# Feed-forward on the unnormalised residual, with the inverse root multiplied into gate and value, and its last output by halves of the tokens

### Which function is being tuned?

```python
def rms_norm_2(x, gain):
    xf = x.astype(jnp.float32)
    y = xf * lax.rsqrt(jnp.mean(xf * xf, axis=-1, keepdims=True) + EPS)
    return (y * gain.astype(jnp.float32)).astype(x.dtype)
...
        mix = jnp.concatenate([lru_o, gla_o], axis=-1) @ w_out[l]
        x = x + mix

        h = rms_norm_2(x, norm2[l])
        gate, up = jnp.split(h @ w_ffn_in[l], 2, axis=-1)
        x = x + (jax.nn.silu(gate) * up) @ w_ffn_out[l]
    return rms_norm_2(x, final_norm)
```

### What does the change do?

- Blocks of the feed-forward's operand are the residual times the norm weight; the inverse root, spread over all partitions and copied to `TOKENS`, is multiplied into gate and value after the products.
- The blocks are made and split during the output projection, and the feed-forward's first products take them in the order `BLOCKS`. Token sums and the spread stand among the products of round 0.
- The low part of the output weight is written in place of the raw weight (131.5 KB) in all rounds but the last, whose raw weight has another place.
- Output pieces in round 1 stand 2, 3, 3, 0 behind the four groups of products, in place of 2, 2, 2, 2.
- The last output (rounds 20 and 21 together) is computed for tokens 512 to 1023 first, then for tokens 0 to 511, with three single banks in turn; squares, sums, transposes, scaling and stores follow by halves too.

The diff, cut to its core:

```diff
     def pe_second_out():
         for f, t in enumerate(S_OUT):
-            pe_tile(t, HM, LM, made=(lambda k: m_low.at(2, k)) if f == 0 else None)
-        pe_stay_awake(8, 4)
-        pe_token_sums(3, 4, LAST.sq)
-        pe_stay_awake(5, 5)
-        pe_spread(3, LAST)
-        pe_stay_awake(13, 0)
+            if f < DT - 1:
+                pe_tile(t, HM, LM, made=(lambda k: m_low.at(2, k)) if f == 0 else None)
+        for k in range(DT):
+            last = pe_feature(t, k, HM, LM)
+            if k % 2 and k < DT - 1:
+                last.then_inc(*out_freed.up("mix", k))
...
+                for k in BLOCKS[:-1]:
+                    act_block_high(k)
...
             dve_residual(t, f, at=LAST)
+            dve_block(f)
             dve_add_square(3, f, LAST.sq)
+        for k in BLOCKS[:4]:
+            dve_block_low(k)
         dve_last_residual(t, at=LAST)
+        dve_block(DT - 1)
+        for k in BLOCKS[4:6]:
+            dve_block_low(k)
         for h in range(2):
             dve_add_last_square(3, h, LAST.sq)
+        for k in BLOCKS[6:]:
+            dve_block_low(k)
         dve.wait_ge(*tok_summed.at(3))
...
-    OW = place("OW", 131.5, [P, DM])
+    OW = [place("OW0", 131.5, [P, DM]), place("OW1", 63, [P, DM])]
     A_OW = [[place(f"{n}{i}", kb, [P, SEQ], F32R) for n, kb in zip(("AH", "AL", "OWH", "OWL"), kbs)]
-            for i, kbs in enumerate(((115, 127.5, 135.5, 139.5), (51, 55, 59, 63)))]
+            for i, kbs in enumerate(((115, 127.5, 135.5, 131.5), (39, 47, 55, 63)))]
+    TOKENS = place("TOKENS", 139.5, [P, SEQ])
...
         sp_pair(0)
         for j in range(NPAIR):
             if j:
-                sp_pair(j)
+                if j + 1 < NPAIR:
+                    sp_pair(j + 1)
+                sp.wait_ge(*(y_done.at(j - 1, DT - 1) if j < NPAIR - 1 else ws_used.at(at_use(j, M5))))
                 sp.wait_ge(*ow_low.at(j - 1))
             else:
                 sp.wait_ge(*w_used.at(S_OUT[-1]))
-            sp.dma_start(OW[:, :], d["w_ffn_out_2"][0][rows(j), :]).then_inc(*ow_loaded.landed(j))
+            sp.dma_start(out_weight(j), d["w_ffn_out_2"][0][rows(j), :]).then_inc(*ow_loaded.landed(j))
+            if j == 0:
+                sp_pair(1)
...
     def dve_block(f):
         c, i = divmod(f, HK)
-        dve.scalar_tensor_tensor(RAW[c][:, :, i, :], LAST.x[:, f, :].rearrange("p (n t) -> p n t", n=2), col["norm2"][:, f:f + 1],
-                                 ps[:, 6:8, :], ALU.mult, ALU.mult).then_inc(*b_raw.up(f))
+        dve.wait_ge(*ev_dve.at(S_OUT[f]))
+        dve.tensor_scalar(RAW[c][:, :, i, :], LAST.x[:, f, :].rearrange("p (n t) -> p n t", n=2), col["norm2"][:, f:f + 1],
+                          None, ALU.mult).then_inc(*b_raw.up(f))
...
-        elif k == 0:
-            pe.wait_ge(*(product_made.at(j - 1, 1) if g else silu_made.at(j - 1)))
+        if k == 0:
+            pe.wait_ge(*(m_added.at(j - 1, "value" if g else "gate") if j else ev_dve.at(S_OUT[DT - 2:][(S_OUT[0] + g) % 2])))
...
     def pe_ffn():
-        for k in range(DT - 2):
-            for g in range(2):
-                pe_plain(0, g, k)
-        for g in range(2):
-            for k in range(DT - 2, DT):
-                pe_plain(0, g, k)
+        for i in range(0, DT, 2):
+            for g in (range(2) if i else (S_OUT[0] % 2, (S_OUT[0] + 1) % 2)):
+                for k in BLOCKS[i:i + 2]:
+                    pe_plain(0, g, k)
+            if i == 2:
+                pe_token_sums(3, 4, LAST.sq)
+            elif i == 4:
+                pe_spread(3, LAST)
         for j in range(1, NPLAIN):
-            for o in range(4):
+            for o, ys in enumerate((range(2), range(2, 5), range(5, DT), ())):
                 for k in range(HK * (o % 2), HK * (o % 2 + 1)):
                     pe_plain(j, o // 2, k)
-                pe_y(j - 1, 2 * o)
-                pe_y(j - 1, 2 * o + 1)
+                for n in ys:
+                    pe_y(j - 1, n)
...
+    def act_inverse_by_token():
+        act.wait_ge(*spread_turned.at(3))
+        act.activation(TOKENS[:, :], pair(6), ACT.Copy).then_inc(*scale_copied.up("tokens"))
 
     def act_silu(j):
-        act.wait_ge(*ws_used.at(at_use(j, 1)))
-        if j:
-            act.wait_ge(*product_made.at(j - 1, 1))
-        act.activation(CG[:, :], pair(0), ACT.Silu).then_inc(*silu_made.up(j))
+        act.wait_ge(*m_added.at(j, "gate"))
+        act.activation(CG[:, :], CG[:, :], ACT.Silu).then_inc(*silu_made.up(j))
 
     def act_silu_half(j, h):
-        act.wait_ge(*m_added.at(j, "3+5" if h else "gate"))
+        act.wait_ge(*m_added.at(j, "scaled gate", h))
         act.activation(CG[:, halves(h)], CG[:, halves(h)], ACT.Silu).then_inc(*silu_made.up(j, h))
...
             dve_add(j, "3+5", M5, CG[:, N2], CG[:, N2], bank[BANK[M5]], copied=(M5, 0))
+            dve_by_token(j, CG, "gate", 1, "3+5")
...
             dve_add(j, "value", M1, CU[:, N2], CU[:, N2], bank[BANK[M1]], waits=("3-2+6",))
+            dve_by_token(j, CU, "value", 0, "2+4")
+            dve_by_token(j, CU, "value", 1, "value")
             dve_product(j, 1)
         elif o == M7:
             dve_add(j, "gate", M7, CG[:, N1], CG[:, N1], bank[BANK[M7]], waits=("1+4-5",))
+            dve_by_token(j, CG, "gate", 0, "gate")
             dve_a_low(j, 1)
             dve_product(j, 0)
             dve_a_low(j, 0)
 
+    def dve_by_token(j, values, name, h, made):
+
+        dve.wait_ge(*m_added.at(j, made))
+        dve.tensor_tensor(values[:, halves(h)], values[:, halves(h)], TOKENS[:, halves(h)], ALU.mult).then_inc(
+            *m_added.up(j, "scaled " + name, h))
+
+    def dve_plain(j, g, name, values):
+
+        if g == 0 and j == 0:
+            dve.wait_ge(*scale_copied.at("tokens"))
+        elif g == 0:
+            dve.wait_ge(*product_made.at(j - 1, 1))
+        dve.wait_ge(*ws_used.at(at_use(j, 2 * g + 1)))
+        dve.tensor_tensor(values[:, :], pair(2 * g), TOKENS[:, :], ALU.mult).then_inc(*m_added.up(j, name))
+
     def dve_product(j, h):
         if j < NPLAIN:
             dve.wait_ge(*silu_made.at(j))
-            dve.wait_ge(*ws_used.at(at_use(j, 3)))
-            dve.tensor_tensor(CU[:, halves(h)], ps[:, 2 + h, :], CG[:, halves(h)], ALU.mult).then_inc(*product_made.up(j, h))
+            dve.wait_ge(*m_added.at(j, "value"))
         else:
             dve.wait_ge(*silu_made.at(j, h))
-            dve.wait_ge(*m_added.at(j, ("2+4", "value")[h]))
-            dve.tensor_tensor(CU[:, halves(h)], CU[:, halves(h)], CG[:, halves(h)], ALU.mult).then_inc(*product_made.up(j, h))
+            dve.wait_ge(*m_added.at(j, "scaled value", h))
+        dve.tensor_tensor(CU[:, halves(h)], CU[:, halves(h)], CG[:, halves(h)], ALU.mult).then_inc(*product_made.up(j, h))
...
-    PAIRS = (0, 2, 6, 4)
+    PAIRS = (0, 2, 4, 6, 0, 2, 0, 2)
+    ORDER = [(n, h) for h in (1, 0) for n in range(DT)]
+    NBANK, SUMS = 3, 7
...
+    def pe_last_start(i):
+        n, h = ORDER[i]
+        pe.wait_ge(*(y_added.at(LAST_Y, *ORDER[i - NBANK]) if i >= NBANK else y_added.at(LAST_Y - 1, DT - 1)))
+        pe_last_pair(LAST_Y, n, h, last=False)
+
+    def pe_last_out(i):
+        n, h = ORDER[i]
+        if i >= NBANK:
+            pe_last_start(i)
+        pe_last_pair(LAST_Y + 1, n, h, first=False).then_inc(*y_done.up(LAST_Y, n, h))
...
     def pe_end():
-        pe.wait_ge(*y_added.at(LAST_Y, DT - 2))
-        pe_stay_awake(10, 5)
-        for t in range(2):
+        for i in range(NBANK):
+            pe_last_start(i)
+        for n in range(DT):
+            pe_last_out(n)
+            if n >= 2:
+                for t in (4, 5):
+                    pe_end_turn(t, n - 2)
+        for n in range(DT):
+            pe_last_out(DT + n)
+            if n == 0:
+                for t in (4, 5):
+                    pe_end_turn(t, DT - 2)
+            elif n == 1:
+                pe_half_sums(1)
+                for t in (4, 5):
+                    pe_end_turn(t, DT - 1).then_inc(*out_turned.up(t))
+            elif n in (4, 5):
+                pe_whole_turn(n + 2, out_scaled(n))
+        for t in (0, 1):
+            pe.wait_ge(*out_scaled(t + 6))
+            for f in range(DT - 1):
+                pe_end_turn(t, f)
+        pe_half_sums(0)
+        for t in (0, 1):
             pe_end_turn(t, DT - 1).then_inc(*out_turned.up(t))
-        pe_token_sums(4, 4, LAST.sq, by_halves=False)
-        for t in range(2, TT):
-            if t == 2:
-                pe.wait_ge(*y_added.at(LAST_Y, DT - 1))
-            elif t == 3:
-                pe.wait_ge(*ms_made.at(4))
-            else:
-                pe.wait_ge(*out_scaled(t - 4))
-            for f in range(DT):
-                last = pe_end_turn(t, f)
-            last.then_inc(*out_turned.up(t))
+        pe_whole_turn(2, y_added.at(LAST_Y, DT - 1, 0))
+        pe_whole_turn(3, ms_made.at(4, 0))
...
     def dve_end():
-        dve_add_square(4, DT - 1, LAST.sq)
-        dve.wait_ge(*tok_summed.at(4))
```

(224 more changed lines are left out.)

### Where does the old version spend its time?

One profiled execution on the slowest core, in us unless ns is written; L12 is line 12 of the kernel. 1 busy time (PEld: TensorE's weight loads), 2 busy tenths in 40 slices (PEclk: granted clock), 3 DMA queues, 4 the chain that ended last, 5 costly groups with the idle time before them and its releaser, 6 DMA issues.

```text
span 2327.3 us, 29639 instructions
## 1 busy us (share of the span) xinstructions
PE 2258.5 (97%) x11342; PEld 1795.0 (77%) x11342; DVE 1410.2 (61%) x1784; ACT 1045.0 (45%) x1644; POOL 985.5 (42%) x674
## 2 busy tenths in 40 slices
PE   5999999999999999999999999999999999999998
PEld 5888755478888888866688677888878888888887
DVE  6256678668885275268845663442876666666665
ACT  5323265488883264357734562222333333333334
POOL 1111188546652138853122121122365555665551
PEclk9999999999999999999999999999999999999999
DMA  8255300010003133220031311132111111111111
GB/s 318 78 154 161 118 1 5 5 34 1 1 1 118 37 130 109 73 73 11 34 103 43 126 37 37 37 118 64 28 54 55 55 55 55 54 46 47 55 55 73
DMA packets 156385, 154.74 MB, mean 66 GB/s; under 512 B 12550, under 2 KB 141620, under 8 KB 154324
## 3 DMA queue, kind: packets, MB, share of 16 engines
q1 hardware_dynamic: 156244, 152.84, 21.1%
HBM read 128.05 MB, written 20.97 MB: 64 GB/s over the span
## 4 chain that ended last, share of the span: by engine, by line
PE 84%; ACT 5%; DVE 4%; issue 3%; POOL 2%; DMA 1%; SPq 0%; ACTq 0%; DVEq 0%; POOLq 0%
PE ps L256 29%; PE ps L3219 15%; PE ps L3236 9%; PE ps L1946 6%; PE ps L1366 3%; PE ps L1377 2%; PE ps L1165 2%; PE ps L2256 2%; PE ps L2239 2%; PE ps L2225 2%; PE ps L1188 2%; PE ps L1175 1%; PE ps L1348 1%; POOL WSL L3136 1%; ACT B_PR L1249 1%
## 5 line engine op out<-in xcount | busy, mean ns | idle before, releaser
L243 POOL TENSOR_TENSOR WL<-WR,WH 128x1024 fp32r<-128x1024 f32 (+2 forms) x71 | 163.9, 2309 | 656.2 <-ACT WH L238 656.0
L256 PE MATMUL ps<-HH,WH 128*128 128x512 f32 (+2 forms) x880 | 279.8, 399 | 0.4 <-issue 0.3
L256 PE MATMUL ps<-HL,WH 128*128 128x512 f32 (+2 forms) x880 | 273.6, 392 | 0.0
L256 PE MATMUL ps<-HH,WL 128*128 128x512 f32 x848 | 263.2, 392 | 0.0
L3449 DVE TENSOR_TENSOR XF<-ps,XF 128x1024 f32<-128x1024 f32 x168 | 201.6, 1220 | 32.5 <-PE ps L3236 25.9
L3219 PE MATMUL ps<-HC,WSH 128*128 128x512 f32 x640 | 197.1, 389 | 0.0
L256 PEld LDWEIGHTS ps<-HL,WH 128*128 128x128 f32 (+2 forms) x880 | 164.0, 186 | 37.7
L256 PEld LDWEIGHTS ps<-HH,WH 128*128 128x128 f32 (+2 forms) x880 | 160.2, 187 | 38.1 <-issue 5.3
L256 PEld LDWEIGHTS ps<-HH,WL 128*128 128x128 f32 x848 | 160.5, 189 | 34.2
L3136 POOL TENSOR_TENSOR WSL<-WSR,WSH 128x512 fp32r<-128x512 f32 x100 | 131.4, 1314 | 107.5 <-ACT WSH L3130 107.5
L3130 ACT ACTIVATE WSH<-WSR 128x512 fp32r<-128x512 f32 x100 | 62.9, 629 | 218.2 <-POOL WSR L3118 218.2
(11 more groups left out here) (460 smaller groups left out, 5309.6 us busy)
## 6 DMA issues: line engine op xcount, KB each, us to landing
WS<-in_w_ffn_in SPq DMA_DIRECT2D x44, 512.0 KB, 5.1
MKW<-in_ada_w SPq DMA_DIRECT2D x32, 512.0 KB, 4.1
spill<-X SPq DMA_DIRECT2D x3, 4096.0 KB, 13.9
OW<-in_w_ffn_out SPq DMA_DIRECT2D x22, 512.0 KB, 3.6
WR<-in_w_in SPq DMA_DIRECT2D x19, 512.0 KB, 3.8
WR<-in_even_w_in SPq DMA_DIRECT2D x17, 512.0 KB, 4.1
AWK<-in_ada_w SPq DMA_DIRECT2D x8, 1024.0 KB, 9.3
X<-spill SPq DMA_DIRECT2D x2, 4096.0 KB, 13.6
```

What stands on the lines that cost most here:

```text
L243: pool.tensor_tensor(low[:, :, :], raw[:, :, :], high[:, :, :].bitcast(F32), ALU.subtract).then_inc(*w_low.up(t))
L256: last = pe.matmul(ps[0:w.out, 2 * s + h, :], wt[:, k, :], x[:, k, halves(h)], start=(k == 0 and n == 0), stop=(k == w.kt - 1 and n == len ...
```

### How long did it take before?

| what | before |
|---|---|
| median time of 3 runs (lowest to highest) | 2332.33 us (2331.25 to 2334.07) |
| the profiled execution's own time, its span | 2328.58 us, 2327.3 us |
| granted TensorE clock, mean | 0.993 |
| busy share TensorE, VectorE, ScalarE, GpSimd | 97%, 61%, 45%, 42% |
| 16 token sums ahead of the feed-forward (at 1624.72) | 1.95 us |
| 8 transposes of the spread inverse (at 1627.87) | 1.97 us |
| output weight of one round, median from issue to landing | 3.6 us |
| end of the last output matmul of the feed-forward | about 2307.7 us |

### What happened to the run time?

The kernel now needs 3.9% more time.

The changed kernel takes 2423.11 us (median of 4 runs, 2420.82 to 2425.57), the kernel before 2331.79 us in the runs beside it: a ratio of 1.0393, 95% interval 1.0380 to 1.0407, or 91.3 us more. The profiled execution of the changed kernel took 2422.82 us, with a span of 2421.5 us.

The account below looks back on a forecast made before the run. The prediction took TensorE to bound the feed-forward. From 2332 us it took off 9 us of gains at start and end and added 72 us for the rounds: 2395 us, range 2350 to 2428.

Parts of the forecast that it names:

- The place where it bites: Third output piece of each round: VectorE's first addition, fed by the product's tail through ScalarE and GpSimd, has 0.4 us slack.
- The late load: Output weight's load waits for the last output at 1989.85; split begins near 1993.7, not 1989.95; GpSimd's subtraction meets VectorE's multiplications.
- The multiplications at 0.65 us each: Product's tail in each round: two for value, one for gate, one more ahead of the addition, about 0.65 us each.
- The term of the rounds: Rounds of 29.9 us: addition 2 to 5.5 us later, 4 us beyond the slack, in 18 rounds: 72 us lost.
- The gains, 5 us at the start and 4 at the end: Feed-forward starting at once gains about 5 us; half the tokens' stores under the other half's matmuls gain another 4 us.
- the prediction's 11.1 us: Between the projection's last matmuls (1622.6 us) and the feed-forward's first (1633.7): 11.1 us for the norm before the change.

### Why the prediction held, and where its sizes were off

The main cause of the measured 91.3 us is the rounds: between the same addition in round 2 and in round 21 the changed kernel takes 95.8 us longer, because each round's tail on VectorE, ScalarE and GpSimd has outgrown the time in which TensorE had other work. With the multiplications left out and the output weight loaded early again, the kernel took 2323.57 us and its rounds 29.95 us, as before.

- *The place where it bites.* The prediction said that VectorE's first addition to the residual has 0.4 us of slack before the third output piece and that the product's tail feeds it through ScalarE's and GpSimd's order. Right: in 18 rounds of the changed kernel that addition ends 28.1 us of TensorE's waits, up to 2.1 us each. The high part of the hidden values, at the end of the same tail, ends another 37.6 us at the first piece, of which the prediction had not spoken; but the chain of waits runs through the third piece alone, and where TensorE's clock fell between the two pieces the wait at the third shrank to 0.5 us and the round stayed at 34.6 us.
- *The late load.* It said that the raw output weight, overwritten by its low half, can be loaded only after the last output piece, so that GpSimd's subtraction falls on VectorE's work. Right: with the late load kept and the multiplications left out the kernel took 2365.09 us, its rounds 2.0 us longer, and VectorE's two-input operations ended 0.53 us after GpSimd's.
- *The multiplications at 0.65 us each.* Too small. With the multiplications kept and the output weight loaded early the kernel took 2403.17 us, and its rounds at full clock were 3.0 us longer, more than four times 0.65 us less 0.4 us of slack. They too meet GpSimd there: two of them took 2.08 us together, where 1.29 us is their time without it.
- *The term of the rounds, 18 times 4 us, or 72 us.* This is the term that was mis-sized: 4.65 us a round at full clock, and 1.6 us more in each of the 5 rounds in which TensorE's granted clock was low behind the third piece. From round 2 to round 21 it measured 95.8 us. The prediction had reckoned with no change of the clock in the rounds.
- *The gains, 5 us at the start and 4 at the end.* Too high. In the changed kernel they are 1.5 and 1.7 us. At the start TensorE waits 5.0 us for the first gate bank, where the prediction's 11.1 us, less 3.9 for sums and transposes and 5 of gain, had left about 2; behind the wait the matmuls run at a granted clock of 0.76 for 5 us. At the end the transposes wait 2.2 us for the scaled residual, and the granted clock is 0.74 over the next 6.5 us. With the early load restored and the multiplications left out, the gain over before was 6.3 us, so the idea was sound and 9 us somewhat high.
- *What no term covers.* The profiled execution of the changed kernel was 1.6 us behind already at the last transpose before the output projection (1513.7 us against 1512.1), where the change has not begun. So up to round 2 the two spans differ by no more than 0.1 us, though the change gained 1.5.

The mis-sized terms, 24 us too little loss and 6 us too much gain, have the same sign: the sum came to 2395 us, 28 us under the measured time, which lies inside the range, near its upper end. (These two and the 1.6 us make 31 us; the profiled spans differ by 94.2 us, the medians by 91.3.) So the direction and the path were right in the main; the sizes were not.

### What carries over to other kernels?

A kernel in which the bound engine never waits can still stand 0.4 us from waiting in every round: before work is added to a helper engine, follow the chain behind it to the bound engine's next wait, and multiply what exceeds the slack by the rounds. A buffer that is saved by writing in place turns a load made a round ahead into one on the chain, and its consumers then run at another time, beside other work. Moving a multiplication behind a product pays only if what it frees once (here some 6 us, start and end together) is more than it adds in all the rounds.

### What did the runs show of the hardware?

- With the output weight loaded late and the multiplications left out, VectorE and GpSimd took turns, one operation each, where both had two-input work on SBUF queued: ends at 1982.04, 1982.57, 1983.73, 1984.27, 1985.43 and 1985.97 us. An operation of 0.69 us took up to 1.77 us there and 2.69 us in the changed kernel, while an addition that reads a PSUM bank kept its 0.69 us.
- TensorE's granted clock went to the lower level in rounds whose idle stretches were all short: 13 times in 20 rounds with idle stretches of about 0.4 and 2.1 us (the multiplications kept, the weight loaded early), 11 times with 2.0 and up to 2.1 us (the changed kernel), once with a single one of 1.6 to 1.9 us (the multiplications left out, the weight loaded late), and never in the kernel before, whose TensorE did not wait there.
- What such a fall cost depended on its place: 1.6 us behind the third output piece, nothing that the round's length shows ahead of it, where TensorE was to wait anyway. Which rounds are hit stays open: no run here changed the idle stretches or the rounds' length alone.
